# Decoder trunk on one core: the MLP's up projections as seven block products for eight

## The edit

The 1024 x 256 weight of an up slab is cut into 2 x 2 blocks (input channels by output channels) and the activation into 2 x 2 blocks (input channels by tokens). The product is formed from seven block products instead of eight, with sums of weight blocks and sums of activation blocks before them, and sums of block products behind them. A block product is 4 x 3 matmuls of half the tokens (264 or 256 columns), in one PSUM bank.

For each up slab VectorE makes the four weight sums (`s2`, in place, `s34`); ScalarE makes the high parts of seven blocks, and the negative of the first four; an accumulating DMA, issued by GpSimd, adds the exact values to these negatives, which gives their low parts; GpSimd subtracts for the other three. VectorE adds the block products in and out of PSUM. The sums of activation blocks are made once a layer, behind the output projection. For down slabs ScalarE makes the high part and GpSimd the low part. `hid` has one buffer, and each up block is followed by its own down block. One step order of VectorE in attention and one GpSimd wait there are altered too.

```diff
-MLP_ORDER = [("up", 0), ("up", 1), ("down", 0), ("up", 2), ("down", 1), ("up", 3), ("down", 2), ("down", 3)]
+MLP_ORDER = [(what, g) for g in range(4) for what in ("up", "down")]
...
+QUAD = SLAB // 4
+KH = NT // 2
+F_A11, F_S1, F_A12, F_S2, F_A22, F_S3, F_S4 = range(7)
+G_B11, G_T1, G_T2, G_B21, G_B22, G_T3, G_T4 = range(7)
+PRODUCTS = [(F_A11, G_B11, "p1"), (F_S1, G_T1, "p5"), (F_A12, G_B21, "p2"), (F_S2, G_T2, "p6"), (F_S3, G_T3, "p7"), (F_A22, G_T4, "p4"), (F_S4, G_B22, "p3")]
+P_BANK = {"p1": (6, 6), "p6": (6, 6), "p5": (7, 7), "p2": (0, 4), "p3": (1, 5), "p4": (2, 2), "p7": (3, 3)}
+Q_FULL = 5
+N_FORMS = 20
...
-     "last": "2 stats 1 g 1 q 1 rk 2 k0 1 g 1 m00 4 g 1 m01 2 g 1 m02 4 k1 g 1 c0 sub- m10 4 g 3 m11 4 m12 g c1 sub0 2 ln g"},
+     "last": "stats 1 g q rk 3 k0 2 g 2 m00 5 g 1 m01 2 g 1 m02 4 k1 g 1 c0 sub- m10 4 g 3 m11 4 m12 g c1 sub0 2 ln g"},
...
+            for layer in range(LAYERS):
+                load_slabs(start, up_slab(layer, 0, 2))
+                for g in range(4):
...
+                def down_low(g, d):
+                    s = down_slab(layer, g, d)
+                    split_low(s % 2, s // 2, layer * N_HIGH + N_QKV + N_PW + N_O + 4 * g + d + 1)
+                def early_low(g, m):
+                    b, n = m % 2, up_nth(layer, g, m)
+                    pool.wait_ge(w_neg, n + 1)
+                    if n > 1:
+                        pool.wait_ge(low_landed[b], 32 * (n // 2))
+                    chain.link(nc.gpsimd.tensor_tensor(tick[:], ones[:, 0:1], ones[:, 0:1], ALU.mult))
+                    pool.dma_start(w_lo[:, b, 0:3 * QUAD], w_raw[:, b, 0:3 * QUAD], accum_op=ALU.add).then_inc(low_landed[b], 16)
+                    pool.dma_start(w_lo[:, b, 3 * QUAD:SLAB], s2[:, b, :], accum_op=ALU.add).then_inc(low_landed[b], 16)
+                def late_parts(g, m, parts):
+                    b, n = m % 2, up_nth(layer, g, m)
+                    for k in parts:
+                        source = w_raw[:, b, 3 * QUAD:SLAB] if k == 0 else s34[:, (k - 1) * QUAD:k * QUAD]
+                        if k < 2:
+                            pool.wait_ge(w_late, 2 * n + k + 1)
+                        for c in range(0, QUAD, P):
+                            cut = slice(k * QUAD + c, k * QUAD + c + P)
+                            last = nc.gpsimd.tensor_tensor(x_lo[:, b, cut], source[:, c:c + P], x_hi[:, b, cut], ALU.subtract)
+                        last.then_inc(late_low if k < 2 else w_ready, 1)
+                plain, summed = (0,), (1, 2)
+                early_low(0, 0)
+                for g in range(4):
+                    early_low(g, 1)
+                    if g == 0:
+                        late_parts(g, 0, plain + summed)
+                        late_parts(g, 1, plain + summed)
+                        early_low(g, 2)
+                    else:
+                        late_parts(g, 1, plain)
+                        early_low(g, 2)
+                        late_parts(g, 1, summed)
+                    late_parts(g, 2, plain)
+                    early_low(g, 3)
+                    late_parts(g, 2, summed)
+                    late_parts(g, 3, plain + summed)
+                    for d in range(4):
+                        down_low(g, d)
+                    if g < 3:
+                        early_low(g + 1, 0)
+                        late_parts(g + 1, 0, plain + summed)
+                done = (layer + 1) * SLABS // 2
...
+            def up_products(layer, g, m):
+                n, b, s = up_nth(layer, g, m), m % 2, up_slab(layer, g, m)
+                n2 = span(layer)[1] // 2
+                formed = layer * N_FORMS if (g, m) == (0, 0) else None
+                tiles = (layer * A_TILES + A_MLP + 8 * g) // 2
+                pe.wait_ge(low_landed[b], 32 * (n // 2 + 1))
+                pe.wait_ge(w_form, n + 1)
+                if n:
+                    pe.wait_ge(u2_done, n)
+                if formed is not None:
+                    pe.wait_ge(f_ready, formed + 2 * KH)
+                for k, (f, x, name) in enumerate(PRODUCTS):
+                    if name == "p5" and n:
+                        pe.wait_ge(c22_done, n)
+                    if name == "p6":
+                        pe.wait_ge(p1_done, n + 1)
+                    elif name == "p2" and m < 2:
+                        if (g, m) == (0, 1):
+                            pe.wait_ge(sums_read, layer + 1)
+                        pe.wait_ge(a_free[0], tiles)
+                        pe.wait_ge(a_free[1], tiles)
+                    elif name == "p2":
+                        pe.wait_ge(hid_ready, 2 * (n - 1))
+                    elif name == "p7":
+                        if m:
+                            pe.wait_ge(hid_ready, 2 * n - 1)
+                        pe.wait_ge(late_low, 2 * n + 2)
+                    elif name == "p3":
+                        pe.wait_ge(w_ready, s + 1)
+                    hi, low = (w_hi[:, b, :], w_lo[:, b, :]) if f < 4 else (x_hi[:, b, :], x_lo[:, b, :])
+                    f0 = (f if f < 4 else f - 4) * QUAD
+                    for kc in range(KH):
+                        if formed is not None and k >= 2:
+                            pe.wait_ge(f_ready, formed + 2 * KH + 3 * kc + {G_B21: 1, G_T2: 2}.get(x, 3))
+                        cut = slice(f0 + kc * P, f0 + kc * P + P)
+                        for j, (w, act_) in enumerate([(hi, uh), (hi, ul), (low, uh)]):
+                            last = nc.tensor.matmul(quad(layer, m, name), w[:, cut], act_[:, x, kc, 0:n2],
+                                                    start=(kc == 0 and j == 0), stop=(kc == KH - 1 and j == 2))
+                    if f == F_S4:
+                        last.then_inc(w_used, 1)
+                    elif f != F_S1:
+                        last.then_inc(q_full, 1)
...
                     if what == "up":
-                        a_slabs(layer, S_MLP + 4 * k, A_MLP + 8 * k, 2, u2, (u_ready, (layer * 2 + 1) * NT))
-                        if g == 0:
-                            partition_sums(layer, n_summed, layer + 1, sumsq)
+                        for m in range(4):
+                            if (g, m) == (0, 1):
+                                for name in [("r", layer)] + ([("r0", layer)] if 0 in q_tiles(layer) else []):
+                                    pe.wait_ge(t_free[ROUND[name] % 2], ROUND[name] // 2 + 1)
+                                mlp_sums(layer)
+                            up_products(layer, g, m)
                     else:
-                        a_slabs(layer, S_MLP + 4 * k, A_MLP + 8 * k, 2, hid[g % 2], (hid_ready, (layer * 4 + g) * NT))
+                        pe.wait_ge(hid_ready, (layer * 4 + g) * NT + 6)
+                        a_slabs(layer, S_MLP + 4 * k, A_MLP + 8 * g, 2, hid, (hid_ready, (layer * 4 + g) * NT), pairs=True)
...
+            def down_high(layer, g, d):
+                s = down_slab(layer, g, d)
+                act.wait_ge(w_used, s - 1)
+                w_high_part(layer, s)
+            def early_neg(layer, g, m):
+                b, n, s = m % 2, up_nth(layer, g, m), up_slab(layer, g, m)
+                act.wait_ge(sum_early, n + 1)
+                if m < 2:
+                    act.wait_ge(w_used, s - 1)
+                else:
+                    act.wait_ge(q_full, Q_FULL * (n - 2) + 3)
+                nc.scalar.mul(w_lo[:, b, 0:3 * QUAD], w_raw[:, b, 0:3 * QUAD], -1.0)
+                nc.scalar.mul(w_lo[:, b, 3 * QUAD:SLAB], s2[:, b, :], -1.0).then_inc(w_neg, 1)
+            def early_high(layer, g, m):
+                b = m % 2
+                nc.scalar.copy(w_hi[:, b, 0:3 * QUAD], w_raw[:, b, 0:3 * QUAD])
+                nc.scalar.copy(w_hi[:, b, 3 * QUAD:SLAB], s2[:, b, :]).then_inc(w_form, 1)
+            def late_plain(layer, g, m):
+                b, n, s = m % 2, up_nth(layer, g, m), up_slab(layer, g, m)
+                act.wait_ge(w_landed[b], 16 * (s // 2) + 16)
+                act.wait_ge(w_used, s - 1 if m > 1 else up_slab(layer, g - 1, m + 2) + 1 if g else up_slab(layer, 0, 0))
+                nc.scalar.copy(x_hi[:, b, 0:QUAD], w_raw[:, b, 3 * QUAD:SLAB]).then_inc(w_late, 1)
+            def late_sums(layer, g, m):
+                b, n = m % 2, up_nth(layer, g, m)
+                act.wait_ge(sum_late, n + 1)
+                nc.scalar.copy(x_hi[:, b, QUAD:3 * QUAD], s34[:]).then_inc(w_late, 1)
+            def first_product(layer, g, m):
+                n = up_nth(layer, g, m)
+                act.wait_ge(q_full, Q_FULL * n + 1)
+                if n:
+                    act.wait_ge(c22_done, n)
+                nc.scalar.copy(q_p1[:, 0:span(layer)[1] // 2], quad(layer, m, "p1")).then_inc(p1_done, 1)
+            def hidden_high(layer, g, m, j):
+                done = 2 * up_nth(layer, g, m) + 2 - j
+                act.wait_ge(tile_sum, done)
+                announce(act, nc.scalar.activation(halves(relu[:, j, :], layer), up_tile(layer, m, j), ACT.Relu), relu_done, done)
```

(173 more changed lines are left out.)

170 lines of the change are left out of this document (119 added, 51 removed).

## The program it belongs to

```python
for l in range(DEPTH):                       # DEPTH = 2, D_MODEL = 1024, D_FF = 4096
    u = rms_norm(h, norm_mix[l])
    proj = u @ w_in[l]                       # GLU, q, k, v, gates
    ...                                      # causal convolution branch, attention branch, gates
    h = h + merged @ w_o[l]

    u = rms_norm(h, norm_mlp[l])
    h = h + jnp.square(jax.nn.relu(u @ w_up[l])) @ w_down[l]
```

## Where the time went without the edit

| | |
|---|---|
| median time | 1854.65 us |
| profiled execution: its own time, and its span | 1856.7 us, 1854.9 us |
| TensorE matmul busy | 1830.2 us (99%) |
| VectorE busy | 1125.7 us (61%) |
| ScalarE busy | 568.8 us (31%) |
| GpSimd busy | 1336.4 us (72%) |
| chain that ended last | TensorE 87%, GpSimd 6%, issue 3%, VectorE 2%, ScalarE 2% |

### Its profile

How to read it: one execution, slowest core, us unless ns; L and a number is a source line. 1 busy time by engine, 2 the same in 40 slices (tenths; PEclk the granted TensorE clock), 3 DMA queues, 4 the chain that set the end, 5 groups by cost and what they waited for, 6 DMA issues and landing times.

```text
span 1854.9 us, 34238 instructions
## 1 busy us (share of the span) xinstructions
PE 1830.2 (99%) x12667; PEld 1646.2 (89%) x12667; DVE 1125.7 (61%) x1677; ACT 568.8 (31%) x1449; POOL 1336.4 (72%) x2400
## 2 busy tenths in 40 slices
PE   9999999999999999999999999999999999999999
PEld 9998888889999999999999998887768877888787
DVE  6998988877544333333468989888875433333233
ACT  4135565535332211101021256654362322010100
POOL 3767454647768888888898764446566799898985
PEclk9999999999999999999999999999999999999999
DMA  4221011112322222222232211111123222222232
GB/s 178 91 92 69 24 69 47 46 69 93 138 91 91 76 99 79 96 84 108 105 120 91 91 69 47 69 47 62 54 102 141 100 91 90 91 91 91 90 110 72
DMA packets 25549, 160.64 MB, mean 87 GB/s; under 512 B 3024, under 2 KB 3408, under 8 KB 7776
## 3 DMA queue, kind: packets, MB, share of 16 engines
q1 hardware_dynamic: 21888, 147.01, 22.0%
q10 hardware_dynamic: 3552, 12.15, 1.8%
HBM read 154.85 MB, written 4.29 MB: 86 GB/s over the span
## 4 chain that ended last, share of the span: by engine, by line
PE 87%; POOL 6%; issue 3%; DVE 2%; ACT 2%; DMA 0%; POOLq 0%; SPq 0%; DVEq 0%; ACTq 0%
PE psum L657 63%; PE psum L744 12%; POOL w_lo L545 4%; PE psum L841 2%; PE psum L809 2%; PE psum L758 2%; POOL w_lo L552 1%; PE psum L829 1%; ACT e L1067 1%; POOL w_hi L543 1%; PE psum L817 1%; PE psum L678 1%; PE psum L886 1%; PE psum L858 1%; PE psum L747 0%
## 5 line engine op out<-in xcount | busy, mean ns | idle before, releaser
L657 PE MATMUL psum<-u,w_hi 128*128 128x264 f32 (+1 forms) x4416 | 900.9, 315 | 10.0 <-POOL w_lo L545 5.8
L545 POOL TENSOR_TENSOR w_lo<-w_raw,w_hi 128x128 fp32r<-128x128 f32 x1504 | 761.8, 545 | 7.8
L657 PEld LDWEIGHTS psum<-u,w_hi 128*128 128x128 f32 x4416 | 667.1, 189 | 69.1 <-issue 9.0
L657 PE MATMUL psum<-u,w_lo 128*128 128x264 f32 (+1 forms) x2208 | 558.8, 313 | 0.0
L552 POOL TENSOR_TENSOR w_lo<-w_raw,w_hi 128x128 fp32r<-128x128 f32 x640 | 314.8, 532 | 124.2 <-ACT w_hi L1049 86.5
L657 PEld LDWEIGHTS psum<-u,w_lo 128*128 128x128 f32 x2208 | 362.5, 189 | 25.2
L497 DVE SCALAR_TENSOR_TENSOR psum<-xg,pvec,psum 128x512 f32<-128x512 f32 x440 | 301.1, 750 | 4.5 <-DVE xg L1503 2.2
L744 PE MATMUL psum<-w_hi,u 128*128 128x256 f32 x1536 | 286.4, 286 | 0.6 <-POOL w_lo L552 0.5
L744 PEld LDWEIGHTS psum<-w_hi,u 128*128 128x128 f32 x1536 | 236.3, 188 | 11.4 <-issue 10.3
L744 PE MATMUL psum<-w_lo,u 128*128 128x256 f32 x768 | 215.1, 280 | 0.0
L1670 DVE TENSOR_TENSOR relu<-relu 128x528 f32<-128x528 f32 (+1 forms) x64 | 66.6, 1041 | 234.3 <-ACT u L1249 119.4
(11 more groups left out here) (206 smaller groups left out, 2066.5 us busy)
## 6 DMA issues: line engine op xcount, KB each, us to landing
w_raw<-w_slabs SPq DMA_DIRECT2D x135, 1024.0 KB, 4.8
h<-x_t SPq DMA_DIRECT2D x4, 528.0 KB, 7.3
h<-x_t ACTq DMA_DIRECT2D x1, 2112.0 KB, 9.4
h_spill<-h ACTq DMA_DIRECT2D x8, 264.0 KB, 2.2
h<-h_spill ACTq DMA_DIRECT2D x1, 2112.0 KB, 8.8
out<-h SPq DMA_DIRECT2D x8, 256.0 KB, 2.0
r_b<-r_rows ACTq DMA_DIRECT2D x1, 1584.0 KB, 6.6
r_b<-r_rows ACTq DMA_DIRECT2D x1, 1536.0 KB, 7.4
```

The lines of the kernel that those rows point to most:

```text
L545: last = nc.gpsimd.tensor_tensor(w_lo[:, b, c:c + P], w_raw[:, b, c:c + P], w_hi[:, b, c:c + P], ALU.subtract)
L657: last = nc.tensor.matmul(psum[:, 2 * slot + j, 0:n], w[:, b, cut], src[:, part, kc, at0:at0 + n], start=(kc == 0 and m == 0), stop=(kc == ...
```

## Timing with the edit

Run time went up by 1.1%.

The changed kernel took 1875.79 us (median of four runs, 1872.73 to 1878.18) against 1854.55 us: 1.0113 times the time before, with a 95% interval of 1.0100 to 1.0125. It is 21 us slower where 1834 us was forecast. The profiled execution took 1878.18 us, its span is 1876.4 us.

The account below looks back on a forecast made before the run. The prediction took TensorE to bound the kernel inside both MLPs: 1855 us less 43 for fewer, smaller matmuls plus 22 for stalls gives 1834 us, with 1813 to 1862 us as the range.

Parts of the forecast that it names:

- The gain: Up slabs of both MLPs: 84 matmuls at 10.2 and 9.9 us for 11.65 and 11.1, 43 us off in all.
- The term for the stalls: MLP blocks: engines waiting for one another cost 0.3 us per slab and 1.5 us per block, 10 + 12 us.
- each engine's work for a slab: Per up slab: ScalarE some 8 us, VectorE 7.7 to 10, GpSimd 6.5 and DMA issues; fits in 10 us only just.
- a transfer of 7 us: Up slabs: the accumulating DMA, 1 MB from SBUF to SBUF, takes perhaps 7 us; the plain load takes 4.8.
- a room of 8: Slabs 0, 1 and 3 of an up block leave the accumulating DMA about 8 us.
- a ring: Up slabs: the engines given new work wait for one another in a ring, all fitting in 10 us only just.
- The start of the down blocks: First down slab's low part: ScalarE 1.9 and GpSimd 8.7 us within one 10 us slab; 1.5 us per block for stalls.
- the hidden tiles: End of up blocks: last hidden tiles come about 4.5 us behind the last product, against 4.4 us of cover.
- The other side: Most of 32 up slabs: accumulating DMA or VectorE 2 us over, 64 us for 22, about 1876 us; chance of slower 0.20.

## Afterwards

### Why the prediction was wrong

**The gain was there.** The forecast took 43 us off TensorE's path by pace alone: 84 matmuls of half the tokens for 96 of 264 or 48 of 512 columns. Slabs without a wait took 10.19 and 9.97 us, where 10.2 and 9.9 were said, against 11.65 and 11.14 before. That is 42 us over 32 slabs.

**The term for the stalls failed: 22 us were put down, some 63 came.** The kernel took 1876 us, and 1855 - 42 + 63 is that. The forecast added up each engine's work for a slab (6.5 to 10 us of 10), set a transfer of 7 us against a room of 8, and allowed 0.3 us a slab and 1.5 us a block for stalls. That stood for a ring in which VectorE's sums, ScalarE's negatives, GpSimd's issue, the DMA and ScalarE's high parts follow one another once a slab. Its parts, as the runs showed them:

- **The main cause: the accumulating DMA that makes four of the seven low parts, 34 us.** With it alone left out the kernel took 1841.7 us, and with it went every wait inside the later blocks but one of 0.35 us; the same 338 matmuls of a block took 40.9 us instead of 44.8. The forecast had the transfer nearly right (7 us; it landed in 6.8 in the median) and a room of 8 us, and concluded that it fits. The step that failed is this room: it is a slab less ScalarE's negatives, and leaves out what GpSimd needs to issue. In the second block of layer 0 the buffer of the second slab came free at 678.35 us, and then:

```profile
678.61 1.49 ACT L1224 ACTIVATE w_lo<-w_raw 128x1536 fp32r<-128x1536 f32 x1 [5.88 <-PE psum L789]
680.01 0.61 ACT L1225 ACTIVATE w_lo<-s 128x512 fp32r<-128x512 f32 x1
...
681.75 0.87 POOL L735 DMA_DIRECT2D w_lo<-w_raw  x1 [0.30 <-POOL tick L734]
...
682.34 1.18 POOL L736 DMA_DIRECT2D w_lo<-s  x1
...
690.20 0.39 PE L883 MATMUL psum<-uh,w_hi 128*128 128x264 f32 x1 [1.49 <-DMA w_lo<-s]
```

  From release to use that is 11.85 us, where the slab between lasts 10.19. For the third slab of a block the forecast named no room. In the first blocks TensorE waited longest for it, 5.4 and 5.5 us, in part because the issue came late there: in the run that moved it ahead 2.6 and 4.1 us were left. With DMAs of the same issue but 128 columns, which land in 2.7 us, the kernel took 1860.4 us: the rest of the transit costs 15 us.
- **The other 19 us go with GpSimd's issue, the short transit and what the issue does beside it, which the forecast didn't have.** In the changed kernel, when GpSimd had issued a DMA and ran its pieces right behind, VectorE's instructions with two SBUF inputs took up to 3.8 us for 0.7. In the second block of layer 0 it reads like this (POOL is GpSimd, DVE VectorE):

```profile
703.38 1.19 POOL L736 DMA_DIRECT2D w_lo<-s  x1
703.94 4.00 POOL L747 TENSOR_TENSOR x_lo<-s,x_hi 128x128 fp32r<-128x128 f32 x8
707.29 2.75 POOL L747 TENSOR_TENSOR x_lo<-w_raw,x_hi 128x128 fp32r<-128x128 f32 x4
...
708.04 1.70 DVE L1972 TENSOR_TENSOR s<-w_raw,s 128x512 f32<-128x512 f32 x1 [1.69 <-POOL x_lo L747]
...
711.14 0.41 DVE L2008 TENSOR_TENSOR r_inv<-psum,r_inv 128x264 f32<-128x264 f32 x1
...
711.70 0.36 PE L883 MATMUL psum<-uh,w_hi 128*128 128x264 f32 x1 [0.67 <-DVE r_inv L2008]
```

  VectorE's weight sum waits 1.69 us for GpSimd's pieces, is then held for 1 us, and the sum that frees the next slab's bank, next in its list, comes too late for TensorE. Counted from the same GpSimd step ahead of the issue, the eight pieces in this place are done after 5.6 us here and after 4.4 us in the kernel without the DMAs, where the weight sum then takes its usual 0.69 us: 1.2 us are GpSimd's later work and 1.0 us the hold. With the small DMAs the same sum took 1.69 us. What each costs over the whole run no run separates. The Trainium skill, "SBUF — State Buffer", section "Who interferes with whom", says that a VectorE instruction with two SBUF inputs contends with a GpSimd instruction that reads SBUF, and that one with at most one SBUF input, outside its two-port modes, doesn't. The traces agree: full-width products with one input in PSUM stayed at 0.69 to 0.71 us throughout. How long a hold lasts the traces alone show: in the run with one ScalarE step moved, one VectorE subtraction waited out twelve of GpSimd's pieces, 5.6 us.
- **The first block of each layer, about 24 us, had no term at all.** Even without the DMA these two blocks took 49.3 and 48.2 us for 40.8 and 39.9, and TensorE waited 4.2 and 4.6 us ahead of them; about 2 us of that stood there before. There the sums of activations, the norm and the weights' parts meet on ScalarE and VectorE, and the first slab's high parts stood behind the seventh channel block; that this crowding makes the whole 24 us is argued, not shown. Behind such waits the granted clock fell: in the changed kernel the third slab, behind a wait of 5.4 us, ran at a mean of 0.80 and took 12.6 us for 10.2. Moving those high parts one channel block ahead took 3.8 us off the wait in layer 1, and a VectorE subtraction that was held for 5.6 us behind a GpSimd DMA issue gave it back: 1878.6 us. Moving the third slab's steps ahead too gave 1876.6 us.
- **The start of the down blocks was priced too high.** The first down slab's low part came 0.7 to 1.0 us late in the later blocks, some 5 us in all; 12 us were set for it with the hidden tiles, for which TensorE has no wait in the trace.

**The order of the blocks was no cause.** The kernel before with only the new order took 1855.2 us, 1.0002 times its time.

**The other side was named and given too little.** The forecast said that the accumulating DMA, or VectorE in step with it, could cost 2 us a slab and end at 1876 us, and gave all ways to slower a chance of 0.20. The time is that to the microsecond, by chance: the DMA with its companions costs 34 us, 1 us a slab and not 2, and most of the rest is the first blocks, which this side didn't name either. The profile before held a warning: VectorE's addition of two SBUF tiles took 1.28 us in the mean there, where the shortest took 0.69 us. And three engines that the forecast itself put at 6.5 to 10 us of a slab's 10 leave little for a chain whose links each end on another engine.

### What to carry to other kernels

When a change trades matmuls for work on the other engines, add up the longest chain from one engine to the next between a buffer's release and its next use, with issue and landing times, not only each engine's busy sum; here no engine but TensorE was over 70% busy, and TensorE still stood idle 45 us longer than before. A DMA issued by GpSimd amid its own elementwise work costs more than its transit: look at the maximum, not the median, of VectorE's instructions with two SBUF inputs near it. To find out which of many small waits is the cause, leave one suspect out: waits that name ScalarE and VectorE went away here with the DMA. Price the first block of a stage by itself, where buffers and engines are still in the stage before.

### What the runs showed of the hardware

- An accumulating DMA within SBUF of 768 KB and one of 256 KB, issued together by GpSimd, landed in 5.9 and 6.8 us; plain copies of the same sizes issued by ScalarE landed in 3.6 and 3.8 us, and accumulating ones of 64 KB in 2.4 and 2.7 us. For a DMA issued by GpSimd the Trainium skill, "DMA: Bandwidth & Descriptors", section "Anatomy of one DMA — SWDGE (gpsimd) path", gives 2.0 us plus the bytes over 436,000 a us. Worked out from that, as an estimate, 768 KB would take 3.8 us and 64 KB 2.2 us; the accumulating DMA took 2.4 us when small, near it, and 5.9 us when large, 2 us above it.
- GpSimd spent 0.9 and 1.2 us on the two issues by the trace, and its 128-column pieces right behind them showed 1077 ns in the median instead of 463. They overlap: eight of them took 4.00 us instead of 3.40.
- A VectorE subtraction of 256 columns with both inputs in SBUF took 5.62 us instead of 0.42 when it began 0.4 us behind the start of the second issue, in the run with one ScalarE step moved; VectorE's busy time fell from 1311.5 to 1280.5 us with the DMAs left out, at the same 2085 instructions.
